# An encoder block with 32 experts: expert biases turned once behind the logits, the residual copied by ScalarE, routing waits filled with identity products

### Which function is being tuned?

```python
def moe_ffn(h, w_router, b_router, w_gate, b_gate, w_up, b_up, w_down, b_down):
    logits = (h @ w_router + b_router).astype(jnp.float32)
    top_vals, top_idx = lax.top_k(logits, TOP_K)
    gates = jax.nn.softmax(top_vals, axis=-1)
    ...
    def expert_block(args):
        e, toks, wts = args
        xb = h[toks]
        g = xb @ w_gate[e] + b_gate[e]
        u = xb @ w_up[e] + b_up[e]
        g = jnp.minimum(g, SWIGLU_LIMIT)
        u = jnp.clip(u, -SWIGLU_LIMIT, SWIGLU_LIMIT)
        act = (u + 1.0) * (g * jax.nn.sigmoid(SWIGLU_ALPHA * g))
        return (act @ w_down[e] + b_down[e]) * wts[:, None].astype(h.dtype)
    ...
# in the block around it:
x = x + mix @ w_out[l]
x = x + moe_ffn(rms_norm(x, ffn_norm[l]), ...)
return rms_norm(x, final_norm)
```

### What does the change do?

The gate and up biases of all experts are turned by 16 transposes of 32 x 128 behind the logits into PSUM, copied to SBUF by ScalarE, and indexed by expert instead of by pass; VectorE's loop over the passes becomes one loop per expert. ScalarE copies the residual into PSUM in place of TensorE's identity products, which shifts some PSUM banks of the last projection. Identity products whose result nobody reads are put before three waits of the routing (`keep_busy`: 7, 4 and 6). The down biases are added inside the first pass, between two groups of transposes, in place of after expert 0, and their load is issued earlier.

```diff
--- before.py
+++ after.py
@@ -83,7 +83,7 @@
 PT_BANK = (5, 6)
 O_BANK = (7, 0)
 OPA_BANK = (1, 2, 1, 2)
-OPB_BANK = (5, 6, 7, 0)
+OPB_BANK = (4, 5, 6, 7)
 
 
 PAIRS = tuple((j, j + GROUP_A) for j in range(GROUP_A)) + \
@@ -223,8 +223,7 @@
 
         q_flat = qT_a[:, :, :].rearrange("p k s -> p (k s)")
         q_flat_b = qT_b.rearrange("p k s -> p (k s)")
-        n_bias = 2 * FC * TABLE
-        bias_p = q_flat[:, 0:n_bias].rearrange("p (b q) -> p b q", q=TABLE)
+        bias_e = q_flat[:, 0:2 * FC * E].rearrange("p (e b) -> p e b", b=2 * FC)
         rT = wo_flat[0:E, 5440:5440 + 2 * SEQ].rearrange("e (j s) -> e j s", j=2)
 
         lg, gt, eq, sel, ew, ex, wt, rk, rkc = (
...
@@ -412,7 +411,7 @@
 
             for n, (done, value) in enumerate(((qk_turned, 7), (qk_turned, 7), (oproj_done, 4), (pv_done, len(PAIRS)),
                                                (oproj_done, 8), (logits_done, 1), (logits_done, 1), (r_step, R_PSUM),
-                                               (residual_done, 1))):
+                                               (residual_done, TC))):
                 e, u = divmod(13 + n, UNITS)
                 sp.wait_ge(done, value)
                 if done is residual_done:
@@ -432,7 +431,7 @@
                 sp.wait_ge(unit_used[u_before], upto)
                 load_unit(sp, e, u)
                 if n == PLACES + 3:
-                    sp.wait_ge(biases_done, 2)
+                    sp.wait_ge(biases_done, 1)
                     sp.dma_start(fgain, final_norm.rearrange("(a d) -> a d", a=1).broadcast_to([P, D])).then_inc(fgain_in, 16)
             for c in range(TC):
                 sp.wait_ge(fin_ready, c + 1)
@@ -483,10 +482,6 @@
             norms(6, 10, 9, D, 1)
 
 
-        def bias_of(j):
-            return bias_p.rearrange("p (m j h) q -> p j h m q", j=2, h=2)[:, j]
-
-
         @block.scalar
         def _(act):
             for i, (v, a, n) in enumerate(((attn_norm, 0, KC), (ffn_norm, KC, KC),
@@ -580,8 +575,18 @@
             for c in range(TC):
                 act.wait_ge(x1_ready, 6 + 2 * c)
                 sum_squares(acc[:, c, :], (qT_a, kT)[c][:, 0:4, :].rearrange("p k s -> p (k s)"), 6 + c)
-
-
+            for c in range(TC):
+                act.activation(sums[c][:, :], acc[:, c, :], ACT.Copy).then_inc(residual_done, 1)
+
+
+            act.wait_ge(biases_done, 1)
+            act.wait_ge(sq_done, 8)
+            act.dma_start(bd, b_down[0].rearrange("e (j n) -> e j n", j=2)).then_inc(bd_in, 16)
+            for j in range(2):
+                last = act.activation(bias_e.rearrange("p e (m j h) -> p j h m e", j=2, h=2)[:, j],
+                                      banks[3][:, j * FC * E:(j + 1) * FC * E].rearrange("p (h m e) -> p h m e", h=2, e=E),
+                                      ACT.Copy)
+            last.then_inc(bias_ready, 1)
             act.wait_ge(r_step, R_MAX)
             for c in range(TC):
                 last = act.activation(ex[:, c, :], lg[:, c, :], ACT.Exp, bias=nv0[:, c:c + 1])
@@ -595,17 +600,9 @@
                 act.wait_ge(gathered, n)
                 act.activation(in_twos_out(xrow), in_twos(banks[X_BANK][:, 0:256]), ACT.Copy).then_inc(xrow_ready, 1)
 
-            def one_pass(p, first):
+            def one_pass(p):
                 act.wait_ge(unit_used[7], p + 1)
-                if not first:
-                    act.wait_ge(gu_turned, p)
                 act.activation(in_twos_out(gurow), in_twos(banks[ROWS_BANK][:, :]), ACT.Copy).then_inc(gurow_ready, 1)
-                if first:
-                    act.wait_ge(biases_done, 1)
-                    act.dma_start(bd, b_down[0].rearrange("e (j n) -> e j n", j=2)).then_inc(bd_in, 16)
-                    act.wait_ge(biases_done, 2)
-                    act.activation(bias_of(1), banks[TURNED_BANK][:, :].rearrange("p (h m q) -> p h m q", h=2, q=TABLE),
-                                   ACT.Copy).then_inc(biasu_ready, 1)
                 rows_out(p + 2)
                 act.wait_ge(gate_clamped, p + 1)
                 act.activation(sg, g_part, ACT.Sigmoid, scale=ALPHA).then_inc(sig_ready, 1)
@@ -615,9 +612,8 @@
                 act.activation(yrows, banks[Y_BANK][:, :], ACT.Copy).then_inc(yrows_ready, 1)
 
             rows_out(1)
-            one_pass(0, True)
-            with act.Fori(1, passes) as p:
-                one_pass(p, False)
+            with act.Fori(0, passes) as p:
+                one_pass(p)
 
             for c in range(TC):
                 act.wait_ge(sums_done, c + 1)
@@ -637,6 +633,11 @@
                 last = pe.transpose(banks[7][:, at:at + KC // 2],
                                     ffn_rows[:, :].rearrange("j (p k) -> j k p", k=2)[:, kk, :], ident[0:KC // 2, 0:KC // 2])
             last.then_inc(gains_turned, 1)
+
+            def keep_busy(n, bank=X_BANK):
+
+                for _ in range(n):
+                    pe.matmul(banks[bank][:, SEQ:SEQ + P], ident, ident, start=True, stop=True)
 
             def turn_rows(src, bank_of, chunks=range(KC)):
 
@@ -768,7 +769,8 @@
                 turn_probs(i)
             weigh_values(len(PAIRS) - 1)
             pe.wait_ge(o_ready, len(PAIRS))
-            turn_rows(o, (3, 4), range(4, 8))
+            pe.wait_ge(x1_ready, 3)
+            turn_rows(o, (1, 3), range(4, 8))
             for i in range(4):
                 project_out(1, i)
 
@@ -782,14 +784,16 @@
                     last = pe.matmul(banks[0][:, c * E:(c + 1) * E], hT[:, k, c * P:(c + 1) * P], wr[:, k, :],
                                      start=(k == 0), stop=(k == KC - 1))
             last.then_inc(logits_done, 1)
+            for j, (b, landed) in enumerate(((bg, bg_in), (bu, bu_in))):
+                pe.wait_ge(landed, 16)
+                for m in range(FC):
+                    at = (j * FC + m) * E
+                    last = pe.transpose(banks[3][:, at:at + E], rows_of(b, m), ident[0:E, 0:E])
+            last.then_inc(biases_done, 1)
             pe.wait_ge(cst_in, 16)
 
-            for c in range(TC):
-                for n in range(2):
-                    last = pe.matmul(banks[SUM_BANK[2 * c + n]], ident, acc[:, c, n * 512:(n + 1) * 512], start=True,
-                                     stop=False, skip_group_check=True)
-            last.then_inc(residual_done, 1)
-
+
+            keep_busy(7, TURNED_BANK)
             pe.wait_ge(r_step, R_SEL)
             pe.matmul(banks[1][:, 0:E], tri, sel[:, 0, :], start=True, stop=True)
             pe.matmul(banks[1][:, E:2 * E], tri, sel[:, 1, :], start=True, stop=False)
@@ -802,10 +806,12 @@
             pe.matmul(banks[2][0:E, 0:1], tri_in, npass[:, MOST:MOST + 1], start=True, stop=True).then_inc(cum_done, 1)
 
             pe.wait_ge(r_step, R_WT)
+            pe.wait_ge(bias_ready, 1)
             for c in range(TC):
                 pe.transpose(banks[3][0:E, c * P:(c + 1) * P], rkc[:, c, :], ident)
                 last = pe.transpose(banks[3][0:E, SEQ + c * P:SEQ + (c + 1) * P], wt[:, c, :], ident)
             last.then_inc(turned_done, 1)
+            keep_busy(4)
 
             pe.wait_ge(r_step, R_PICK)
             pe.matmul(banks[1][0:1, 0:1], ones[0:1, 0:1], ones[0:1, 0:1], start=True, stop=True)
@@ -817,6 +823,7 @@
                     last = pe.matmul(banks[1][:, at:at + TABLE], rT[:, j, c * P:(c + 1) * P], oh[:, :],
                                      start=True, stop=True)
             last.then_inc(picks_done, 1)
+            keep_busy(6)
             pe.wait_ge(tab_ready, 1)
 
             def passes_upto(e):
@@ -904,17 +911,10 @@
                     if last:
                         out_of.then_inc(sums_done, 1)
 
-            def biases(bank, b, landed):
-
-                pe.wait_ge(landed, 16)
-                for m in range(FC):
-                    last = pe.matmul(banks[bank][:, m * TABLE:(m + 1) * TABLE],
-                                     rows_of(b, m), oh[:, :], start=True, stop=True)
-                last.then_inc(biases_done, 1)
-
             def down_biases():
 
                 pe.wait_ge(bd_in, 16)
+                pe.wait_ge(residual_done, TC)
                 for c in range(TC):
                     for n in range(2):
                         pe.matmul(banks[SUM_BANK[2 * c + n]], rT[:, 1, c * P:(c + 1) * P], bd[:, n, :],
@@ -923,17 +923,13 @@
             def one_pass(p, first, e):
                 pe.wait_ge(xT_ready, p + 1)
                 gates_and_ups(e)
+                gather(p + 2)
+                if not first:
+                    pe.wait_ge(gu_biased, p)
+                turn_gu(p)
                 if first:
-                    biases(Y_BANK, bg, bg_in)
-                    biases(TURNED_BANK, bu, bu_in)
-                    gather(p + 2)
-                    pe.wait_ge(biasg_ready, 1)
-                    pe.wait_ge(biasu_ready, 1)
-                    turn_gu(p)
+                    down_biases()
                 else:
-                    gather(p + 2)
-                    pe.wait_ge(gu_biased, p)
```

(30 more changed lines are left out.)

### What did one profiled run look like?

The page is one execution under the profiler, slowest core; times in us unless marked ns, Lnnn a source line. Parts: engine busy times, 40 slices in busy tenths (PEclk is TensorE's granted clock), DMA queues, the critical chain, the costliest instruction groups (busy, mean ns, idle before and its releaser), DMA issues.

```text
span 1102.0 us, 17184 instructions
## 1 busy us (share of the span) xinstructions
PE 923.9 (84%) x6829; PEld 372.6 (34%) x6829; DVE 230.0 (21%) x681; ACT 158.2 (14%) x356; POOL 13.8 (1%) x35
## 2 busy tenths in 40 slices
PE   7999979999997897666669999999879765656897
PEld 4565543333332332221213333333223211111332
DVE  3245441122221221111101222221212110111221
ACT  1223211111110111000001111111101000000111
POOL 1100000000000000000000000000000000000000
PEclk9999986999999998888789999999999786878999
DMA  9963238969999999999999999999999999999995
GB/s 322 410 260 153 87 137 360 420 266 422 422 421 422 420 422 421 421 420 422 421 421 422 422 420 421 422 421 420 421 421 420 422 420 421 421 421 421 420 422 235
DMA packets 64378, 421.13 MB, mean 382 GB/s; under 512 B 8012, under 2 KB 9192, under 8 KB 15176
## 3 DMA queue, kind: packets, MB, share of 16 engines
q1 hardware_dynamic: 62656, 419.77, 92.4%
q10 hardware_dynamic: 1672, 0.62, 0.2%
HBM read 419.32 MB, written 1.05 MB: 381 GB/s over the span
## 4 chain that ended last, share of the span: by engine, by line
PE 42%; DMA 30%; SPq 18%; DVE 5%; issue 2%; ACT 2%; DVEq 0%; ACTq 0%; POOL 0%
SPq L381 18%; DMA ring<-w_up 17%; PE bank L856 16%; PE bank L872 9%; DMA ring<-w_down 7%; PE bank L673 4%; DMA acc<-w_up 3%; DMA wout_a<-w_up 2%; PE bank L833 2%; PE sums L673 2%; DVE wout_a L1238 2%; PE bank L739 2%; PE bank L885 1%; PE sums L739 1%; DVE wout_a L1252 1%
## 5 line engine op out<-in xcount | busy, mean ns | idle before, releaser
L856 PE MATMUL bank<-ring,wout_a 128*32 128x512 f32 x2792 | 397.0, 664 | 129.4 <-DMA ring<-w_up 106.8
L856 PEld LDWEIGHTS bank<-ring,wout_a 128*32 128x32 f32 x2792 | 115.4, 117 | 396.5 <-issue 395.5
L872 PE MATMUL bank<-ring,wout_a 128*32 128x512 f32 x1424 | 169.3, 605 | 23.1 <-DVE wout_a L1252 16.0
L1238 DVE TENSOR_TENSOR wout_a<-bank,qT_a 128x512 f32<-128x512 f32 x48 | 33.2, 692 | 728.4 <-PE bank L885 728.4
L602 ACT ACTIVATE wout_a<-bank 128x512 f32<-128x512 f32 x48 | 28.7, 597 | 497.1 <-PE bank L856 497.1
L902 PE MATMUL sums<-wout_a 64*128 64x512 f32 x384 | 95.4, 615 | 0.8 <-ACT wout_a L615 0.8
L872 PEld LDWEIGHTS bank<-ring,wout_a 128*32 128x32 f32 x1424 | 48.4, 110 | 109.9 <-issue 63.1
L833 PE MATMUL bank<-xs,wout_a 128*32 128x256 f32 x784 | 58.4, 413 | 1.6 <-DVE wout_a L1207 1.6
L615 ACT ACTIVATE wout_a<-bank 128x512 f32<-128x512 f32 x48 | 28.7, 598 | 196.4 <-PE bank L872 196.4
L833 PEld LDWEIGHTS bank<-xs,wout_a 128*32 128x32 f32 x784 | 32.7, 120 | 40.0 <-issue 34.7
L856 PE MATMUL bank<-acc,wout_a 128*32 128x512 f32 x168 | 44.6, 656 | 0.0
(11 more groups left out here) (186 smaller groups left out, 539.9 us busy)
## 6 DMA issues: line engine op xcount, KB each, us to landing
ring<-w_gate SPq DMA_DIRECT2D x128, 1024.0 KB, 26.2
ring<-w_down SPq DMA_DIRECT2D x117, 1024.0 KB, 26.1
ring<-w_up SPq DMA_DIRECT2D x105, 1024.0 KB, 26.6
acc<-w_up SPq DMA_DIRECT2D x12, 1024.0 KB, 26.3
wout_a<-w_up SPq DMA_DIRECT2D x11, 1024.0 KB, 26.6
ring<-w_in SPq DMA_DIRECT2D x9, 1024.0 KB, 14.3
wout_a<-w_down SPq DMA_DIRECT2D x6, 1024.0 KB, 25.0
acc<-w_down SPq DMA_DIRECT2D x5, 1024.0 KB, 26.6
```

The lines of the kernel that those rows point to most:

```text
L856: last = pe.matmul(banks[ROWS_BANK][q * SLOTS:(q + 1) * SLOTS, :], x_k, unit(e, 2 * j + side)[:, at:at + 512], start=(k == 0), stop=(k == ...
L872: last = pe.matmul(banks[Y_BANK][q * SLOTS:(q + 1) * SLOTS, :], act_t[:, act_at(k):act_at(k) + SLOTS], unit(e, u)[:, at:at + 512], start=( ...
L1238: dve.tensor_tensor(gu.rearrange("p (b s) -> p b s", s=SLOTS), banks[TURNED_BANK][:, :].rearrange("p (b s) -> p b s", s=SLOTS), bias_p[:, ...
```

### How fast was the old version?

| | before |
|---|---|
| median of 3 runs | 1099.89 us (1099.87 to 1101.04) |
| the profiled execution: its own time | 1103.81 us |
| the profiled execution: span | 1102.0 us |
| mean granted TensorE clock | 0.923 |
| TensorE busy (products) | 923.9 us, 84% |
| VectorE busy | 230.0 us, 21% |
| ScalarE busy | 158.2 us, 14% |
| DMA moved | 421.13 MB, mean 382 GB/s |
| chain that ended last, by engine | PE 42%, DMA 30%, SyncE's queue 18%, DVE 5% |

### Did it help?

The kernel needs nearly the same time, 0.45% less.

The changed kernel takes 1096.61 us (median of 20 runs, 1093.04 to 1100.64), beside 1100.9 us for the kernel before in runs taken together with these (20 runs, 1098.76 to 1104.98): ratio 0.9955, 95% interval 0.9941 to 0.9968. It is faster by about 4.3 to 5 us, where 12.5 were forecast.

What follows compares the result with a forecast made beforehand. TensorE was taken to bound the kernel up to the third expert, then the weight stream. Terms gave 16.4 us with a held clock, about 11 if filling fails, capped near 14.5; 12.5 was taken: 1087.5 us, range 1083 to 1094.

Steps and rivals of the forecast that it cites:

- the stretch: From routing to TensorE's end of the third expert: what TensorE gains there shifts the weight stream and the end.
- the term of the bias products: First pass: its bias products, 4.96 us, leave the path; 16 transposes replace them in routing time where TensorE waits for VectorE.
- The end follows the second expert: TensorE's gain up to the third expert shifts the weight stream, continuous from the tenth slice on, and the end.
- The cap of 14.5 us by the stream: Between routing and the dip's end, some 27 units of 1 MB and biases need about 67 us, capping the gain near 14.5.
- The filling is to hold the clock: Routing to first down products: full clock saves 2.85 us on gates, 2.73 on down products, 1.0 per gather, 2 on small products.
- The down products at full clock, 2.73 us: First down products: at full clock they should take 3.64 instead of 6.37 us, saving 2.73 us.
- The down biases in the wait for the activation, 1.9 us: First pass: down biases, 3.63 us, move into the wait for the activation but outlast it, so 1.9 us is counted.
- The rival by VectorE's loops: VectorE's bound and loop per expert reach the path: about 0.6 us each, 19 us in all, 1106.5 us; chance of slower 0.03.

### Why was the prediction wrong?

The direction, the stretch and the term of the bias products were right, and the size was off by a factor of almost three: 12.5 us forecast, about 4.3 to 5 measured. What failed is the part that was to come from the clock and from the moved down biases.

**What the gain is.** The main cause of the measured gain is that the bias products of the first pass (4.96 us) left the path, which needed the residual off TensorE as well. From the end of the first gate products to the down products the kernel before took 10.60 and 10.65 us in its two profiles; in the three kernels with the gate and up biases turned early and the down biases where they were it took 4.17 us. Nearly 1 us of the difference beyond the bias products is the second gather, which ran at half clock behind them (1.86 us) and at full clock without them (0.92 us). With these two parts alone (no identity products, down biases behind expert 0) the kernel took 1095.97 us, ratio to before 0.9954 (0.9931 to 0.9977); the full change has 0.9955 (0.9941 to 0.9968). With the early biases alone, and the residual still written by TensorE between the logits and the transposes, it took 1099.46 us, ratio 0.9985 (0.9971 to 0.9998), and in its trace the routing waited for the transposes twice over, in TensorE's queue and in ScalarE's, where the exponentials stood behind the copies of the turned biases, and the gates started 5.6 us later than before. The two intervals overlap by a little, and the traces say the same as the medians. So copying the residual by ScalarE is no side matter: it makes the room into which the transposes go.

**The end follows the second expert: right.** The prediction said that what TensorE gains up to the third expert shifts the weight stream and the end. In the eight traces the span ends 893.8 to 894.2 us after the start of the second expert's down products: 1102.0 - 207.99, 1098.7 - 204.86 (the kernel before, twice), 1097.0 - 203.03 (changed), and as closely in the other five. The cap of 14.5 us by the stream was not reached: the DMA still idles at the end of the dip.

**"The filling is to hold the clock": this step failed.** Full clock was to shorten the first gate products by 2.85 us, two gathers by 1.0 each and the small products by 2. In the kernel before, the granted clock was 1.00 until 158.1 us; I took it that more products would keep it there. In the changed kernel it fell to 0.50 (1.2 GHz) at 150.5 us, behind the logits and before the first identity product, and came back only at 167.5 us. The same fall, at 148.6 to 150.8 us, is in all six traces of kernels with the early biases. At half clock the identity products took 3.29, 1.71 and 2.86 us, and as TensorE takes its work in order they held back the routing's products by about 1.2 and 0.75 us and the first gather by 1.3. The gates started 3.1 us later, where I had counted on an earlier start. What came back was 2.65 us in the gate products (9.72 to 7.07), 0.4 and 1.0 us in the two gathers, and nothing in the last routing products (1.71 beside 1.72). With the filling left out the gate products took 8.57 us but started 2.4 us earlier, and the kernel took 1095.53 us, ratio 0.9951 (0.9933 to 0.9969): nothing gained by the filling, nothing measurable lost. The profiled execution is an extreme one in this: its mean granted clock is 0.917, the lowest of the changed kernel's 20 executions, whose median is 0.931, beside 0.924 in the median without the filling. So the filling did raise the clock in most executions, and the time didn't fall with it.

The Trainium skill, on its page "TensorE: Matmul & The Clock Gate" (section "What's actually happening"), says that activity releases the throttle and that the monitor runs freely, not in step with the kernel, so that the point of change varies between runs. The traces agree that it varies, by more than the half microsecond that the page gives: with the same TensorE work the clock came back at 167.5 us in one trace and at 156.2 us in another. The first is not plain in the changed kernel's trace, where TensorE was busy for 16.8 of 17.5 us and the clock stayed at 1.2 GHz nearly to their end.

**The down products at full clock, 2.73 us: mis-sized.** They took 6.06 us in the changed kernel, 0.31 less than before, since the clock fell a second time at 181 us. And the 6.37 us that I started from belonged to one execution: profiled again, the unchanged kernel had 3.64 us there and a span of 1098.7 instead of 1102.0 us. The profiled execution of before took 1103.81 us beside a median of 1099.89; a saving that is read as clock from a trace that slow may already be there in the typical run.

**The down biases in the wait for the activation, 1.9 us: this failed too.** Ahead of the down products it saved 1.3 us: from the end of the turned rows to the down products 5.08 us, in place of 2.71 before the down products and then 3.63 for the biases themselves. But the next expert's pass, which had followed the biases without a gap, took 13.86 instead of 11.27 us up to its down products, with TensorE standing 1.70 us for no wait that the trace shows. The DMA's records point to the loading of code: a packet of an instruction queue stands at 189.4 us, 2.3 us before TensorE goes on, and likewise 2.5 and 2.5 us before it in the two other kernels that have this pause. With the down biases ahead of the second expert a packet stands there too (at 183.8 us in the trace without the move), but the biases run until 186.48 us and cover it. Whose code the packet holds, no trace says. With the down biases back behind expert 0 and all else as changed the kernel took 1093.2 us, ratio 0.9931 (0.9913 to 0.995), the fastest measured here. Its six runs, 1092.48 to 1094.38 us, lie below all eleven of the changed kernel with ScalarE's first pass taken out of its loop (1094.97 to 1101.1), measured together with them, and that second edit alone moved nothing. So, with the filling in place, the move costs about 3.4 us where 1.9 were to be gained. Without the filling it makes no difference that shows: 1095.53 us with the move (ratio 0.9951) and 1095.97 us without (ratio 0.9954, measured at another time and on another chip).

**The rival by VectorE's loops: rightly set aside.** A bound and a loop for each of 32 experts cost nothing that shows: the passes bound by TensorE keep their period of 14.77 us, as in the kernel before. A cost I had not seen was ScalarE's: with its first pass inside the loop, 96 activation table loads of 1.283 us came in, 123 us of ScalarE. They are hidden in a wait for VectorE; with the first pass taken out again the time was 1096.66 beside 1096.61 us. The Trainium skill, page "ScalarE activation tables: per-element evaluation and per-set limits", section "Table sets in the compiler and the runtime", says that the loads are placed per block; the trace agrees, with one of them even before a plain copy in each pass.

**Left open.** Why the clock fell at 148.6 to 150.8 us in six kernels and at about 158 us in both traces of the kernel before. The work behind the logits can't be the whole reason: with the residual products kept there it fell at 148.6 us, ahead of them. Both traces of before, and one of the six others, also had a short fall at 127 us. What else of the earlier stage decides it was not tried. Whether filling pays together with late down biases is open too: with it the kernel took 1093.2 us, ratio 0.9931 (0.9913 to 0.995), and with neither 1095.97 us, ratio 0.9954 (0.9931 to 0.9977). The first is lower by more than 2 us, but the intervals overlap and the two were not measured together.

### What carries over to other kernels?

Work put into an in-order queue to keep an engine warm is work on the path as soon as the clock is down: size it by its time at half clock and leave it room before the next needed instruction. Moving work into a wait is worth what the queue ahead of that wait has free, so check what else stands there (the residual here) and what the moved work had been covering where it stood. And compare the profiled execution's own time with the median before a saving is read from its clock: in this kernel one down stage differed by 2.73 us between two executions of the same code, more than half of the measured gain. The same holds for a trace of the changed kernel: here it was the one with the lowest clock of 20 executions.

### What did the runs show of the hardware?

- TensorE, busy through nearly the whole stretch, stayed at 1.2 GHz from 150.5 to 167.5 us in the changed kernel. With the same TensorE work it was down from 149.4 to 156.2 us in another trace, and with the residual products in that place from 148.6 to 155.5 us.
- The clock fell while the down biases ran inside the first pass: at 181.2, 180.4 and 176.7 us in three traces, though TensorE had been busy without a pause since the first gate products began. Where a wait of 2.3 us for the activation stood in their place it fell as well, at 178.0, 180.8 and 186.2 us.
- TensorE stood 1.70, 2.19 and 0.35 us shortly after the second expert's pass began in the three traces where the down biases didn't stand ahead of it, with no wait in the trace; in the five where they did, this wasn't seen. In all three it went on 2.3 to 2.5 us after a packet of an instruction queue (at 189.4, 185.7 and 188.7 us).
- An activation table load took 1.283 us each of 96 times, and where its input was ready the next activation started 0.01 us behind the load.
